# Splitting the cache copies of a decoder layer into 4 KB elements, in an order of even pairs of rows first

### What does this kernel compute?

```python
def dilated_attn_sample(q, k, v, kv_prev, dil, window):
    kv_all = jnp.concatenate([kv_prev, jnp.stack([k, v], axis=2)], axis=1)
    ...                                  # scores, softmax, weighted values at distances d, 2d, ...
    new_kv = kv_all[:, -min(window, w + t_len):]      # t_len = 8
    return o, lse, new_kv

def decoder_layer(x, ...):
    z = x @ w_in
    ...
    mixed = gates[..., :D_MODEL] * (yc @ w_conv_out) + gates[..., D_MODEL:] * (ya @ w_attn_out)
    x1 = layer_norm(ALPHA * x + mixed @ w_o, ln1_g, ln1_b)
    hid = jnp.square(jax.nn.relu(x1 @ w_up))
    x2 = layer_norm(ALPHA * x1 + hid @ w_down, ln2_g, ln2_b)
    return x2, conv_state, kv_new
```

### Which lines change?

Each copy is described as two interleaved halves of 4 KB elements.

The two sides of every copy are rearranged so that a pair of rows (4 KB) is one element, and so that all even pairs come ahead of all odd pairs. Neighbouring elements are then no longer adjacent in memory. A copy of 504 rows is 252 elements of 4 KB where it was 16 of 63 KB. The bytes, the number of copies, the places where they are issued and everything else stay as they were.

```diff
+        def by_pairs(a):
+            return a.rearrange("(a j r) c -> j a r c", j=2, r=2)
+
         COPIES = []
         for g in range(3):
             W = WIN[g]
...
-                    COPIES.append((kvs_o[g][n, r0:r0 + nr, :], caches[g][n, 8 + r0:8 + r0 + nr, :]))
+                    COPIES.append((by_pairs(kvs_o[g][n, r0:r0 + nr, :]), by_pairs(caches[g][n, 8 + r0:8 + r0 + nr, :])))
```

### What did one profiled run look like?

The page is one execution under the profiler, slowest core; times in us unless marked ns, Lnnn a source line. Parts: engine busy times, 40 slices in busy tenths (PEclk is TensorE's granted clock), DMA queues, the critical chain, the costliest instruction groups (busy, mean ns, idle before and its releaser), DMA issues.

```text
span 1506.7 us, 22209 instructions; the slowest of 8 cores (1476.6 to 1506.7 us)
## 1 busy us (share of the span) xinstructions
PE 1200.2 (80%) x7246; PEld 622.7 (41%) x7364; DVE 741.4 (49%) x1150; ACT 515.8 (34%) x924; POOL 245.9 (16%) x203
## 2 busy tenths in 40 slices
PE   3787889669985678786859779899999998607994
PEld 2454554345542234343425334444444443203442
DVE  2564658425546443232323488555365362502888
ACT  1253445354542353131322156622412313002442
POOL 4332334300004010110100043200000000000244
PEclk9898999868998789898979989999999998958997
DMA  9968335932854186969655864599999999992112
GB/s 170 180 138 178 108 121 161 191 130 91 164 120 134 56 117 114 150 92 141 88 99 97 224 182 154 100 153 166 169 170 153 162 166 171 160 183 62 57 70 112
DMA packets 62061, 205.50 MB, mean 136 GB/s; under 512 B 6144, under 2 KB 41088, under 8 KB 57216
## 3 DMA queue, kind: packets, MB, share of 16 engines
q1 hardware_dynamic: 20656, 133.53, 35.2%
q0 software_dynamic: 41296, 70.55, 33.6%
HBM read 255.01 MB, written 106.89 MB: 240 GB/s over the span
## 4 chain that ended last, share of the span: by engine, by line
PE 62%; DMA 14%; DVE 8%; ACT 5%; issue 5%; another core or an unknown queue 4%; POOL 1%; DVEq 0%; ACTq 0%; SPq 0%; POOLq 0%
PE ps L577 15%; PE ps L877 15%; PE ps L863 15%; DMA arena<-kc 6%; PE ps L843 3%; DMA arena<-xmt 3%; PE ps L632 3%; PE ps L670 2%; PE ps L774 2%; DMA arena<-rows 2%; PE ps L742 1%; DMA vnew<-arena 1%; PE ps L818 1%; DMA arena<-wqk 1%
## 5 line engine op out<-in xcount | busy, mean ns | idle before, releaser
L577 PE MATMUL ps<-arena 128*128 128x512 bf16 (+2 forms) x1702 | 358.5, 360 | 64.3 <-DMA arena<-xmt 26.7
L863 PE MATMUL ps<-arena 128*128 128x512 bf16 (+1 forms) x1254 | 243.3, 350 | 60.2 <-DMA arena<-wup 57.6
L577 PEld LDWEIGHTS ps<-arena 128*128 128x128 bf16 x1760 | 159.9, 103 | 232.3 <-issue 104.1
L877 PE MATMUL ps<-arena 128*128 128x512 bf16 x1065 | 242.2, 385 | 12.2 <-DMA arena<-wdn 6.7
L1114 ACT ACTIVATE arena<-ps 128x512 f32<-128x512 f32 (+1 forms) x160 | 82.1, 529 | 319.3 <-PE ps L863 318.8
L863 PEld LDWEIGHTS ps<-arena 128*128 128x128 bf16 x1280 | 115.6, 99 | 183.0 <-issue 65.7
L1425 DVE TENSOR_TENSOR arena<-ps,arena 128x512 f32<-128x512 f32 x238 | 163.0, 690 | 45.4 <-DVE arena L1425 24.5
L877 PEld LDWEIGHTS ps<-arena 128*128 128x128 bf16 x1088 | 107.3, 99 | 141.5 <-issue 18.9
L1413 DVE TENSOR_TENSOR arena<-arena 128x512 bf16<-128x512 f32 (+1 forms) x80 | 52.3, 653 | 213.3 <-ACT arena L1114 213.3
L1060 ACT ACTIVATE arena<-ps,arena 128x512 f32<-128x512 f32 (+1 forms) x80 | 49.7, 623 | 190.0 <-PE ps L577 187.9
L1187 DVE TENSOR_REDUCE arena<-ps 128x4 f32<-128x1024 f32 x48 | 58.5, 1218 | 60.6 <-PE ps L670 60.6
(11 more groups left out here) (133 smaller groups left out, 1288.8 us busy)
## 6 DMA issues: line engine op xcount, KB each, us to landing
kv512s<-c SPq DMA_DIRECT2D x16, 1008.0 KB, 6.4
kv2048s<-c SPq DMA_DIRECT2D x16, 1008.0 KB, 42.6
arena<-kc POOLq DMA_DIRECT2D x16, 832.0 KB, 16.1
arena<-vc POOLq DMA_DIRECT2D x16, 832.0 KB, 17.3
arena<-tabs SPq DMA_DIRECT2D x21, 512.0 KB, 5.2
arena<-xm SPq DMA_DIRECT2D x17, 512.0 KB, 4.6
y<-arena SPq DMA_DIRECT2D x17, 512.0 KB, 2.6
arena<-wup POOLq DMA_DIRECT2D x8, 1024.0 KB, 65.5
```

Of the source, the lines that this page charges most:

```text
L577: m = pe.matmul(ps[B.bank(key)][:, 0:n], w[:, kc, :], xsrc[:, kc, tok], start=(kc == 0), stop=(kc == KC - 1))
L863: m = pe.matmul(ps[B.bank(x)][:, 0:n], wup_t[G % 2][:, kc, fi * 128:(fi + 1) * 128], x1B[bi][:, kc, :], start=(kc == 0), stop=(kc == KC - 1))
L877: m = pe.matmul(ps[B.bank(key)][:, :], hid[G % 2][bi][:, fi, tt % 4 * 128:tt % 4 * 128 + 128], wdn_t[G % 2][:, fi, hf * 512:(hf + 1) * 512 ...
```

### How long did it take before?

| what | value |
|---|---|
| time, median of 3 runs | 1518.59 us (1518.43 to 1527.45) |
| the profiled execution's own time | 1507.79 us |
| its span on the slowest core | 1506.7 us |
| spans of the 8 cores | 1476.6 to 1506.7 us |
| PE busy | 1200.2 us (80%) |
| chain that ended last | PE 62%, DMA 14%, DVE 8%; of the DMA: kc 6%, xmt 3%, rows 2% |
| queue q1 (SyncE's, with the copies) | 20656 packets, 133.53 MB, 35.2% of 16 engines' span |
| queue q0 (GpSimd's) | 41296 packets, 70.55 MB, 33.6% of 16 engines' span |
| starts of the 2,048-row copies | 485.0 to 1295.7 us |

### Faster or slower?

Slower: a run takes 59.5% more time than it did.

With the change the kernel takes 2431.27 us (median; 2421.21 to 2471.08). Beside it the kernel before took 1521.84 us. The ratio is 1.595, with a 95% interval of 1.586 to 1.604: the kernel is about 60% slower. The profiled execution's span is 2434.1 us on the slowest core.

A forecast was written before the change was run, and what follows sets the result against it. Mostly TensorE bounds the kernel, at two places loads sharing the 16 DMA engines with the large copies. About 45 us off the up-projection wait, 20 off kc, 5 back: 1518.6 - 60 = about 1458 us, range 1405 to 1505 us.

The forecast's parts named there:

- the turn's length: On the DMA engines shared by copies and loads: with 4 KB elements a turn between queues is a sixteenth as long.
- the term for the stores of y: On the copies' queue: copies end later relative to TensorE, stores of y wait behind them with four buffers; 5 us back.
- The row that reassured it: Profile row for the store of y: 4 KB rows, 512 KB landed in 2.6 us, so such elements need not be slow.
- Its strongest way to the slower side: 4 KB elements cost engines more per byte; the full stretch drains perhaps 70 us later, ending near 1540 us; slower: chance 0.10.
- The idea that loads and copies take turns element by element: On the DMA engines: small weight elements stand behind 63 KB ones; with 4 KB, weights land in about 20 us, not 65.5.
- The forecast of about 60 us less: Whole kernel: the predicted net gain, from 1518.6 us to about 1458 us.
- The wait for the up-projection weights: At the last hidden groups of the MLP: of TensorE's one wait of 57.2 us, about 45 us go.
- The waits for kc: In the sample attention: of TensorE's four waits for packed caches, 33.8 us in all, about 20 us go.

### Why was the prediction wrong?

**The main cause.** The change makes a dimension of 2 the outermost one of every copy, and with that only two of the 16 DMA engines carry it. The copies move 87.3 MB (16 x 2664 rows of 2 KB); at the 53.4 GB/s that two engines give they need 87.3 MB / 53.4 GB/s = 1635 us, more than the whole kernel before. SyncE's queue is held for 19.6 us by a large copy (the median), and what it issues after them comes late: the stores of y above all, whose buffers PE then waits for through ScalarE, 684.5 us at once. That two engines are the cause, and not the 4 KB elements, was shown in both directions. With the same 4 KB elements but the dimension of two moved inside, the kernel took 1456.17 us instead of 2431.27. With the dimension of two kept outermost and the elements enlarged to 56 and 64 KB (8 KB in the smallest copies), it took 2390.44 us. With 4 outermost and the 4 KB elements kept it took 1674.81 us, and copies alone moved at 105 GB/s, twice the rate.

The Trainium skill states this rule on its page "DMA: Bandwidth & Descriptors", section "Why a DMA increments its semaphore by 16 and not by 1": the number of engines is the largest one up to 16 that divides the slowest dimension, other than 1, of both patterns. The traces agree: per copy there were 14 small packets fewer than before with 2 outermost and 12 fewer with 4; with 126, 128 or 30 outermost the rule gives 14, 16 and 15 engines, and so 32 x 2 + 16 x 1 = 80 packets fewer than with 16 each, which is what the page of that run shows (6064 where it was 6144).

**Where the loss lies.** The run with the dimension of two inside reaches its first full up-projection of the MLP's repeated groups at 960.72 us, the change at 1284.45 us. So 324 us of the difference of 980 us between the two spans arise ahead of that point, in waits of other engines for transfers of SyncE's queue (109.1 us for residual rows, 70.0 us for rows read back, and smaller ones for stores). The other 656 us arise in the MLP, where the wait of 684.5 us for the store of y lies. That wait spans the backlog: copies were still being issued until 2300.6 us, when PE had stopped at about 1680 us.

**The step that failed.** The prediction took the step from 16 elements of 63 KB to 252 of 4 KB as a change of the turn's length alone, and assumed without a word that all 16 engines go on sharing each copy. It never asked how the elements are dealt out. In its sum the failure shows in the term for the stores of y: it saw that they stand behind the copies in the same queue and took 5 us for it, and with two engines to a copy that wait was 684.5 us. The row that reassured it, a store of y with rows of 4 KB in 2.6 us, has 128 partitions outermost; at 512 KB it moved at about 200 GB/s, so it showed what such elements cost but not how many engines this copy would get.

Its strongest way to the slower side, that 4 KB cost more per byte, was the wrong mechanism: a 4 KB element took 159 ns on its engine (the median in the trace, 25.8 GB/s), and with two outermost and large elements one of 64 KB took 2.42 us (the median, 27.1 GB/s). The 4 KB elements took 159 ns in the median with the dimension of two inside as well, so the order of even pairs first did not make an element slower either. The 1540 us that it gave for this way does not follow from its 70 us (1518.6 + 70 is 1589 us). Nearly all the loss was in the count of engines, 8 times fewer, and not in the cost of an element.

**What held.** The idea that loads and copies take turns element by element, so that shorter elements let the weights through, is borne out where the engines are really shared. With 4 KB elements on nearly all engines (the dimension of two inside) the load of 1024 KB of weights landed in 25.8 us instead of 65.5, the wait of 57.2 us for it vanished, and the kernel took 1456.17 us, 4.4% less than before (interval 3.6 to 5.2%). The copies were not thinned out for it: from 1000 to 1300 us their queue moved 38.80 MB, and 39.83 MB in the kernel before. The Trainium skill, page "DMA: Bandwidth & Descriptors", section "Queues, rings and completion order", says that each DMA engine goes round the queues that have work for it and switches from one to the next only between packets; the shorter landing agrees with it.

That the change itself brought these loads to 10.9 us is by itself no proof of shorter turns, since 14 engines were free of copies then. But with two outermost and elements of 56 and 64 KB as many engines were free, the copies moved at about the same rate, and the same loads landed in 28.1 us. The two descriptions differ in the size of the elements. A load is 128 pieces of 8 KB, eight for each engine, so each piece took about 2.2 us longer (an estimate, 17.2 us over eight), near the 2.42 us of one 64 KB element.

**Terms that were mis-sized.** The forecast of about 60 us less came near what the run with the dimension of two inside gained: its profiled span is 52.8 us shorter than before (1506.7 to 1453.9 us), and its median 68 us lower. That is luck in part, since errors in the sum partly cancel. The wait for the up-projection weights gave 57 us, not 45. The waits for kc gave nothing (34.0 us, where it was 33.8), though 20 us were forecast. They were hardly the copies' doing: in the sample attention the three long loads of kc on the chain that ended last took 23.1 to 26.4 us before and 23.8 to 25.6 us with the change, where 14 engines were free of copies, and the waits were still 27.7 us. Given back were about 8 us, not 5: 4.5 us more for down-projection weights (11.2 us, 6.7 before) and 3.6 us in which TensorE stood behind the store of y. Taken from the 57 us, that leaves 49 us, and the MLP of the profiled executions became 49.8 us shorter.

**What stays open.** How much work SyncE's queue accepts before an issue holds it was not measured directly; an estimate stands in the last section. Nor was the order of even pairs ahead of odd ones tried with many engines, so its own effect on the kernel's time is not known. The runs with large elements and with 4 outermost were made once each; their distances from the kernel before (866 and 151 us) are far beyond the spread of its own runs, 1514.17 to 1529.69 us.

### What carries over to other kernels?

Before reordering the dimensions of a transfer, ask what its outermost dimension will be: here 2 put every copy on two engines, and the same elements with 126 to 128 outermost turned 60% slower into 4% faster. A low DMA share while nothing but such copies moves is the sign of it (0.13 here, two of 16 engines). A chain that runs through the issuing queue points there too (60% in the change), but it can be missing: in the nearly as slow kernel with two outermost and large elements the profile put only 2% of the chain on that queue. The count of small completion packets, beside that of a kernel whose copies use all engines, tells how many engines shared a transfer. To let small loads pass between large copies, cut the elements with an inner dimension and keep a large one outermost, as the 126 and 128 here.

### What did the runs show of the hardware that was not expected?

An issue on SyncE's queue is not free of the transfer's speed. With the same 4 KB elements an issue of a large copy took 3.2 us in the median where nearly all engines shared it, 9.7 us with four and 19.6 us with two, so a slow copy also delays loads and stores of other tiles that are issued after it. With 63 and 64 KB elements on 16 engines, in the kernel before, it took 0.5 us although the DMA engines were as full, so the number of elements counts as well. What the queue had accepted can be estimated from the first store of y, which is issued right after the last copy. With two engines and 4 KB elements it landed after 34.1 us, at 53.4 GB/s 1.8 MB or not quite two copies; with two engines and elements of 56 and 64 KB after 190.8 us, at 54 GB/s some 10 MB or ten copies. The transfers that GpSimd's queue issues were not held in this way: while SyncE's queue crawled, the weights landed in 10.9 us.
